# Expert weights of pairs 3 to 6 loaded 4 MB at a time, both experts in one row of 32 KB

**Profiler page.** The page is one execution under the profiler, slowest core; times in us unless marked ns, Lnnn a source line. Parts: engine busy times, 40 slices in busy tenths (PEclk is TensorE's granted clock), DMA queues, the critical chain, the costliest instruction groups (busy, mean ns, idle before and its releaser), DMA issues.

```text
span 1663.8 us, 19415 instructions
## 1 busy us (share of the span) xinstructions
PE 1609.9 (97%) x8014; PEld 1010.6 (61%) x8014; DVE 758.7 (46%) x1316; ACT 482.1 (29%) x622; POOL 44.9 (3%) x26
## 2 busy tenths in 40 slices
PE   9999999999999999889999999999999999989897
PEld 8888888887434334333469999888753344333342
DVE  5885477754232222222267777684543223212222
ACT  6444456434000000000054665664320000000000
POOL 0000000100000000000040000020000000000000
PEclk9999999999999999999999999999999999999999
DMA  9754656577999999999995544554799999999998
GB/s 367 267 191 163 201 165 201 168 271 304 420 414 421 428 428 428 427 428 424 420 344 166 161 135 154 193 183 151 293 422 422 422 426 428 428 428 428 428 421 316
DMA packets 113641, 535.84 MB, mean 322 GB/s; under 512 B 8832, under 2 KB 28176, under 8 KB 82064
## 3 DMA queue, kind: packets, MB, share of 16 engines
q1 hardware_dynamic: 113120, 534.04, 81.8%
q10 hardware_dynamic: 432, 0.53, 0.1%
HBM read 532.43 MB, written 2.11 MB: 321 GB/s over the span
## 4 chain that ended last, share of the span: by engine, by line
PE 77%; DMA 18%; DVE 1%; ACT 1%; SPq 1%; issue 1%; DVEq 0%; ACTq 0%
PE PS L811 33%; PE PS L1178 19%; DMA DOUBLE<-in_moe_w_down 10%; PE PS L1221 9%; DMA DOUBLE<-in_moe_w_up 8%; PE PS L932 2%; PE PS L1084 2%; PE PS L1121 1%; PE PS L938 1%; PE PS L1122 1%; DMA ring<-in_a_w_in 1%; PE PS L1104 1%; PE PS L1009 1%; PE PS L1368 1%; PE PS L1342 1%; PE PS L1234 1%
## 5 line engine op out<-in xcount | busy, mean ns | idle before, releaser
L1829 DVE TENSOR_TENSOR LO<-ring,HI 128x2048 fp32r<-128x2048 f32 (+1 forms) x122 | 262.5, 2152 | 167.7 <-ACT HI L1454 167.2
L1178 PE MATMUL PS<-DOUBLE,AREA 128*64 128x512 f32 x1136 | 309.5, 600 | 11.3 <-DMA OVD<-in_moe_w_gate 5.4
L1454 ACT ACTIVATE HI<-ring 128x2048 fp32r<-128x2048 f32 (+1 forms) x122 | 219.8, 1802 | 272.1 <-PE PS L811 234.5
L811 PE MATMUL PS<-HI,XT_BOTH 128*128 128x512 f32 (+1 forms) x1344 | 298.0, 373 | 0.6 <-issue 0.6
L811 PEld LDWEIGHTS PS<-HI,XT_BOTH 128*128 128x128 f32 x1344 | 244.0, 188 | 34.9 <-issue 1.9
L1178 PE MATMUL PS<-OVD,AREA 128*64 128x512 f32 x464 | 208.1, 598 | 3.8 <-DMA SPARE<-in_moe_w_up 3.3
L1178 PEld LDWEIGHTS PS<-DOUBLE,AREA 128*64 128x64 f32 x1136 | 98.4, 139 | 180.7 <-issue 180.4
L1221 PE MATMUL PS<-DOUBLE,AREA 128*64 128x512 f32 x592 | 156.3, 595 | 8.0 <-DMA DOUBLE<-in_moe_w_down 7.7
L811 PE MATMUL PS<-LO,XT_BOTH 128*128 128x512 f32 (+1 forms) x672 | 152.5, 368 | 0.0
L2238 DVE TENSOR_TENSOR AREA<-PS,SMALL 128x512 f32<-128x512 f32 x64 | 44.1, 689 | 234.9 <-PE PS L1084 201.6
L1640 ACT ACTIVATE AREA<-PS 128x512 f32<-128x512 f32 x16 | 9.6, 597 | 442.2 <-PE PS L1178 442.2
(11 more groups left out here) (321 smaller groups left out, 1829.4 us busy)
## 6 DMA issues: line engine op xcount, KB each, us to landing
DOUBLE<-in_moe_w_up SPq DMA_DIRECT2D x26, 2048.0 KB, 24.7
DOUBLE<-in_moe_w_gate SPq DMA_DIRECT2D x24, 2048.0 KB, 21.7
DOUBLE<-in_moe_w_down SPq DMA_DIRECT2D x24, 2048.0 KB, 28.8
ring<-in_a_w_in SPq DMA_DIRECT2D x47, 1024.0 KB, 5.2
DOUBLE<-in_moe_w_down SPq DMA_DIRECT2D x26, 1024.0 KB, 8.7
ring<-in_b_w_in SPq DMA_DIRECT2D x32, 768.0 KB, 4.5
DOUBLE<-in_moe_w_gate SPq DMA_DIRECT2D x22, 1024.0 KB, 11.5
DOUBLE<-in_moe_w_up SPq DMA_DIRECT2D x20, 1024.0 KB, 13.9
```

The lines of the kernel that those rows point to most:

```text
L811: mm = pe.matmul(PS[:, banks[t], 0:n], lhs(k0 + kk, t)[part], weights[:, kk, 0:n], start=first and kk == 0 and p == 0, stop=last and kk == ...
L1178: last = pe.matmul(PS[64 * e:64 * e + 64, up, :], tokens_of(c, e), slot(units[e])[:, kk, :], start=(c == 0), stop=(c == DC - 1))
L1454: act.activation(HI[s % 2][:, :, 0:n], ring[PLACE[u]][:, :, 0:n], ACT.Copy).then_inc(sem("hi_ready"), 1)
L1829: tt(LO[PLACE[u]][:, :, 0:n], ring[PLACE[u]][:, :, 0:n], HI[s % 2][:, :, 0:n], ALU.subtract)\
```

**Starting point.**

| | us |
|---|---|
| median of 3 runs | 1663.22 (1662.82 to 1664.18) |
| the profiled execution | 1665.57 |
| its span | 1663.8 |
| TensorE matmuls busy | 1609.9 (97%) |
| VectorE busy | 758.7 (46%) |
| ScalarE busy | 482.1 (29%) |
| DMA | 535.84 MB, mean 322 GB/s |

**Task.**

```python
def moe_ffn(xn, router_w, router_b, w_gate, w_up, w_down):
    xt = xn.reshape(bsz * s, d)
    ...
    hg = jnp.einsum('td,edf->tef', xt, w_gate)
    hu = jnp.einsum('td,edf->tef', xt, w_up)
    a = jax.nn.silu(hg) * hu * gates[..., None].astype(xt.dtype)
    y = jnp.einsum('tef,efd->td', a, w_down)
    return y.reshape(bsz, s, d)
```

**Modification.** The weights of pairs 3 to 6 come from a new input, `quads`, that is laid out on the host: row p of a group holds the same half of gate, up or down of the first expert and then of the second, 32 KB. One load fills four places. The places of these pairs are four groups of four; places 8 and 9 stand idle during them, and the tile SPARE moves behind the tiles HI so that places 10, 11, 16 and 17 are one stretch. A load waits until all four units that lay in its places are used.

```diff
     return k // 4 * 4 + (0, 2, 1, 3)[k % 4]
+QUAD_PAIRS = (3, PAIRS - 1)
+QUAD_SEATS = ((0, 1, 2, 3), (4, 5, 6, 7), (10, 11, 16, 17), (12, 13, 14, 15))
+def quad(k):
+    return QUAD_PAIRS[0] * PAIR_UNITS <= k < QUAD_PAIRS[1] * PAIR_UNITS
 def seat(k):
+    if quad(k):
+        return QUAD_SEATS[(k - QUAD_PAIRS[0] * PAIR_UNITS) // 4 % 4][k % 4]
     if k == ALONE:
         return WIDE + ONCE
...
 def by_columns(u):
     return expert(u) and (u - U_MOE0 if u < U_CKV else u - U_MOE1) >= BY_COLUMNS
+def in_quad(u):
+    return expert(u) and quad(u - U_MOE0 if u < U_CKV else u - U_MOE1)
 def places():
...
             s = (k + U_MOE1 - U_CKV) % RING if k < RING else k
         if by_columns(u):
             held[s] += 2
+        elif in_quad(u):
+            held[s] += 1 if u % 4 == U_MOE0 % 4 else 0
         elif not expert(u) or s % 2 == 0 or split(u):
             held[s] += 1
         slots.append(s)
...
         OVER_DOUBLE = [at(f"OVD{s}", over_at + 2 * s * UNIT_K * UNIT_C * 4, [P, 2, UNIT_K, UNIT_C]) for s in range(2)]
         WIDE_DOUBLE = at("WIDED", over_at - 2 * UNIT_K * UNIT_C * 4, [P, 2, UNIT_K, UNIT_C])
-        DOUBLE = {}
+        DOUBLE, QUAD = {}, {}
+        DOUBLE[RING + 8] = sb("SPARE", [P, 2, UNIT_K, UNIT_C])
+        QUAD[WIDE - 6] = at("QUADX", over_at - 2 * UNIT_K * UNIT_C * 4, [P, 4, UNIT_K, UNIT_C])
+        QUAD[RING + 2] = at("QUADH", over_at + 2 * UNIT_K * UNIT_C * 4, [P, 4, UNIT_K, UNIT_C])
         ring, LO = [], []
         for s in range(RING):
             here = top[0]
+            if s % 4 == 0:
+                QUAD[s] = at(f"QUAD{s}", here, [P, 4, UNIT_K, UNIT_C])
             if s % 2 == 0:
                 DOUBLE[s] = at(f"DOUBLE{s}", here, [P, 2, UNIT_K, UNIT_C])
             ring.append(sb(f"ring{s}", [P, UNIT_K, UNIT_C]))
             LO.append(at(f"LO{s}", here, [P, UNIT_K, UNIT_C], f32r))
         DOUBLE[RING + 2], DOUBLE[RING + 4], DOUBLE[RING + 6] = OVER_DOUBLE[1], WIDE_DOUBLE, OVER_DOUBLE[0]
         DOUBLE[WIDE + 2] = at(f"DOUBLE{WIDE + 2}", x_at, [P, 2, UNIT_K, UNIT_C])
-        DOUBLE[RING + 8] = sb("SPARE", [P, 2, UNIT_K, UNIT_C])
         SMALL = sb("SMALL", [P, SMALL_W])
         VEC = SMALL[:, 0:V_ALL]
         CON = SMALL[:, V_ALL:L_ROUTER]
...
             if PLACE[u] == WIDE + ONCE:
                 return UNIT_ALONE[:, :, :]
+            if in_quad(u):
+                return QUAD[PLACE[u - (u - U_MOE0) % 4]][:, (u - U_MOE0) % 4, :, :]
             return DOUBLE[PLACE[u] // 2 * 2][:, PLACE[u] % 2, :, :]
         def gate_rows(layer):
...
                         sp.wait_ge(sem("over_done"), layer + 1)
                     for n in range(PAIR_UNITS // 2):
                         k = PAIR_UNITS * i + 2 * n
-                        if FINE <= k < PAIRS * PAIR_UNITS - HALVES:
+                        if quad(k):
+                            if k % 4 == 0:
+                                room(k, 4)
+                                sp.dma_start(flat4(QUAD[PLACE[base + k]]),
+                                             w["quads"][layer, i - QUAD_PAIRS[0], n // 2]).then_inc(sem(f"unit_loaded_{PLACE[base + k]}"), 16)
+                        elif FINE <= k < PAIRS * PAIR_UNITS - HALVES:
                             room(k, 2)
                             double(base + k, all_of[k // 2])
                 front = PAIRS * PAIR_UNITS - PAIR_UNITS
...
     }
+def quad_rows(inputs):
+    import numpy as np
+    gate, up, down = (np.asarray(inputs[n]) for n in ("moe_w_gate", "moe_w_up", "moe_w_down"))
+    rows = np.empty((2, QUAD_PAIRS[1] - QUAD_PAIRS[0], PAIR_UNITS // 4, P, 2, 2 * UNIT_K * UNIT_C), np.float32)
+    for i in range(*QUAD_PAIRS):
+        n, h = divmod(i, 2)
+        for e in range(2):
+            x = PER_GRP * (2 * h + e) + n
+            for q in range(2):
+                for at, a in ((2 * q, gate), (2 * q + 1, up)):
+                    rows[:, i - QUAD_PAIRS[0], at, :, e] = a[:, x].reshape(2, 2, P, -1)[:, q]
+                rows[:, i - QUAD_PAIRS[0], 4 + q, :, e] = down[:, x].reshape(2, 2, P, -1)[:, q]
+    return rows.reshape(2, -1, PAIR_UNITS // 4, P, 4 * UNIT_K * UNIT_C)
 def kernel(**inputs):
     import numpy as np
     import concourse.bacc as bacc
...
     nc = bacc.Bacc("TRN2", target_bir_lowering=False, num_devices=1, dynamic_dma_scratch_size=1024)
     arrays = {f"in_{n}": np.ascontiguousarray(inputs[n]) for n in _WEIGHTS}
     arrays.update(laid_out(inputs))
+    arrays["in_quads"] = quad_rows(inputs)
     w = {n[3:]: nc.dram_tensor(n, a.shape, mybir.dt.float32, kind="ExternalInput").ap() for n, a in arrays.items()}
     out = nc.dram_tensor("out", (1, SEQ, D), mybir.dt.float32, kind="ExternalOutput").ap()
     trunk(nc, w, out)
```

**Predicted.** Loads bound the kernel where the change acts, with the DMA engines full at about 428 GB/s. 384 fewer rows per engine at 14.7 ns give 5.6 us, shaded, for a forecast of 1658.8 us, range 1654.8 to 1662.8.

**Effect.** New time over old: 1.0063, so slower.

| | before | after |
|---|---|---|
| median, us | 1663.02 (1662.28 to 1664.18, 4 runs) | 1674.39 (1673.48 to 1675.44, 4 runs) |
| ratio, 95% interval | | 1.0063 [1.0051, 1.0074] |
| span of the profiled execution, us | 1663.8 | 1672.3 |

By the medians the kernel became 11.4 us slower. The ratio, which is not that of the two medians, gives 10.5 us with an interval of 8.5 to 12.3. The two profiled executions differ by 8.5 us, because the one of before lay 2.5 us above its median.

What follows compares the result with a forecast made beforehand.

Steps and rivals of the forecast that it cites:

- The loads set the pace: Where the change acts, in both layers, the 16 DMA engines are full at about 428 GB/s and bound the time.
- Longer rows gain about 5.6 us: In the changed loads, 384 fewer rows per engine at 14.7 ns each save 5.6 us (3.3 to 8.5), then shaded.
- The sum's 471 us: Transfer time for the changed loads of both layers: 201.3 MB at 428 GB/s, with no byte less moved.
- Two more quads, 20 us of transfers, are queued ...; the engines should not run dry: A freed quad waits about 7 us for TensorE, covered by 20 us of transfers queued behind the one landing.
- 16 places instead of 18: Fewer places for the loaded units, named as an added burden; no time was put on it.
- room for four units at once: Each large load needs four free places together, named as an added burden; no separate time was put on it.
- The strongest other way: At the hand-over the first quad waits for unit 61; queue empty some 5 us per layer, near 1669 us; slower 0.09.

**Why the prediction was wrong.**

**The main cause.** The kernel became 11.4 us slower because the DMA engines run out of issued loads once in each layer, where the loads of 4 MB begin: the first of them has to wait for four places that come free late. From 547 to 555 us the engines move 76 GB/s in place of 426, and the two layers together lose 14.3 us of transfers (60 us at 375 in place of 428 GB/s, and 60 us at 378 in place of 427). In the stage that follows TensorE waits for loads, so the time is not made up. The long rows are not needed for it: loads of 2 MB in rows of 16 KB, into the same places and with the same wait, left the same gap (59 GB/s) and took 1680.3 us. When the large loads began one group of four units (1 MiB each) later, with two loads of 2 MB covering the wait, the kernel took 1663.96 us, level with before (1663.61). When they began nine groups later (unit 108), with no gap at their first or their last, it took 1660.74 against 1664.39 us.

**"The loads set the pace": right, with a delay.** TensorE was as busy in the gap as without it, for it was still using units that had landed earlier; the loss came through once these were used up, from 588 us on.

**Longer rows gain about 5.6 us: right in kind, and in size as far as the runs tell.** With 15 of the 24 loads in each layer and no gap the kernel gained 3.7 us (1.8 to 5.8 by the interval); 24/15 of that is 5.8 (2.9 to 9.3). Behind the gap of the first layer the rate is 429 to 433 GB/s in place of 427 or 428. The sum's 471 us for 201.3 MB at 428 GB/s should be 470, which changes nothing. (The Trainium skill, page "DMA: Bandwidth & Descriptors", section "Where 436 GB/s comes from", gives a ceiling of 435.2 GB/s by the ports of SBUF. The fastest slice of 41.8 us of the changed kernel has 436 GB/s, which agrees to within one, though windows of 5 us read up to 465; such a ceiling would leave longer rows little more to give.)

**"Two more quads, 20 us of transfers, are queued ...; the engines should not run dry": the step that failed.** I took the depth of the queue from the steady state and carried it over to the hand-over, where the first quad (a load of 4 MB) follows the last load of 2 MB. In the steady state it is right: the large loads land a median 29.6 us after issue, and no gap is seen there. At the hand-over TensorE was still behind the loads: in the kernel before, loads issued there landed 14.3 to 19.5 us later, so at most 6 to 8 units (2.45 us each at 428 GB/s) of the 18 places were under way, and most of the rest held landed units that it had not used. In the changed kernel the last load of 2 MB went out at 536.5 us and had landed 12.4 us later; the first quad had to wait for the last of the four units in places 0 to 3, until 552.4 us, and then landed in 12.3 us, with nothing ahead of it.

**"16 places instead of 18" and "room for four units at once": both named, neither priced at the hand-over.** With 2 MB loads put into the new places, the kernel took 1680.3 us when each group waited for all four units and 1673.23 us when each load waited for its own two, against 1663.61 us before. So of 16.7 us the wait for four made 7.1 and the new set of places 9.6. The old rotation comes to places 14 to 17 first, which are free early, and the new one leaves them to the end and places 8 and 9 idle; what each of the two costs at the hand-over is not shown. Beyond the hand-over 16 places cost nothing that shows: the kernel with large loads from unit 108 on has them too, and gained. I had compared how many places there are, not in which order they come free.

**The strongest other way, with a chance of 0.09 for slower: the right place and mechanism, too cheap and too unlikely.** It had the first quad wait until TensorE has used unit 61 (the last in places 0 to 3) and put the loss at 5 us in each layer, which gives 1669 us; the trace has just that wait, and about 7 us. The trace of before could have told: loads issued from 530 to 548 us landed 14.3 to 19.5 us later, and TensorE used unit 61 some 16 us after the last load of 2 MB of pair 2 went out.

**What does not add up.** 14.3 us lost less 5.8 gained are 8.5, which is the difference of the two profiled executions, while the medians differ by 11.4 and the ratio gives 10.5 (8.5 to 12.3). Some 2 to 3 us are not placed. And since the 5.8 may be anything from 2.9 to 9.3, the agreement of the 8.5 may be luck.

**What to carry to other kernels.**

Where loads set the pace, look at the places where the size or the order of loads changes, and not at the steady state alone: write down when the last load of the old kind is issued, when the first of the new kind finds its place free, and how long loads take from issue to landing just there; if the wait is longer than the landing time (here 15.9 us between two issues against 12.4), the queue runs empty. A larger load waits for the last of several places, so let the new rotation begin with the places that come free first, or cover the wait with small loads. Check both ends: 14 large loads in each layer lost 7.7 us by the medians when the last two lay in the places that the next stage takes first, and 15 of them, begun one group earlier and ending in other places, gained 3.7 us.

**What the runs showed that I had not expected.**

A gap in the loads leaves no mark on the engine that it hurts where it happens: from 520 to 580 us TensorE is busy for 59.57 us before and after, and the chain of waits names no load until 588 us, 35 us behind the gap (547 to 555 us). The DMA share and GB/s of the slices are where it is seen.

Moving the first large load later by a single group of four units (72 to 76), with two groups of places changed in order, was worth 10.4 us by the medians, and moving it from 112 to 108, which adds one large load in each layer and changes the places in which the last ones lie, 10.6 us: more in either case than the longer rows bring.
